# Routing of a mixture-of-experts step: a shorter VectorE chain, token factors by ScalarE, other slot groups

### What is the reference?

```python
lg1 = t @ rw1 + rb1                      # 4 expert groups
p_top, g_idx = top_k(softmax(lg1), 1)
lg2_sel = lg2[t, g_idx]                  # 4 experts of that group
v2, e_idx = top_k(lg2_sel, 2)
w2 = softmax(v2) * p_top
gates = sum(one_hot(g_idx * 4 + e_idx, 16) * w2)
out = sum over experts of down(silu(gate(t)) * up(t) * gates)
```

### What does the change do?

- Constants: GpSimd fills `prio` itself with four fills of one column each, ahead of everything else; VectorE waits for them (`con` at 4) before its first instruction. `io_f` and `tk_f` are made later, ahead of the wait for the totals.
- The rows past the last token are cleared once, in `ohg`, where they were cleared in both halves of `E`.
- `msk` is made by one instruction in place of four; both halves of `E`, of `pe_f` and of `posf` by one instruction each.
- The scan waits for a new semaphore `tot_mm` behind `psT` alone. The triangle holds -1 on and below its diagonal, so that `upto` plus `psR` is the rank, and the subtraction of `psT` falls away. Prefix sums by one scan over 16 columns; two conversions go into their neighbours.
- `SLOT_TILES` has 5, 5, 4 and 3 tiles (before 5, 4, 4 and 4). In the first three groups VectorE signals behind `J`, the columns (now in `A[:, 0]`) and the gated columns; ScalarE multiplies `A[:, 0]` by the token numbers, one instruction for each tile, and signals `rows_ok`, for which TensorE waits. The last group stays with VectorE.

```diff
NCOL = 52
-SLOT_TILES = ((0, 5), (5, 9), (9, 13), (13, 17))
+SLOT_TILES = ((0, 5), (5, 10), (10, 14), (14, 17))
 def routing(k, a, h2_d, lg, R, W):
...
         n_f = sb("n_f", [P, NE])
-        pz = sb("pz", [P, 2, 2 * NE])
+        pz = sb("pz", [P, 2, NE])
         pe_f = sb("pe_f", [P, 2, NT, NE])
...
             "flag_mm")]
+        tot_mm, rows_ok = k.sem("r_tot_mm"), k.sem("r_rows_ok")
+        SCALED = len(SLOT_TILES) - 1
         def route_pool(pool):
+            for j in range(4):
+                pool.memset(prio[:, j:j + 1], float(4 - j)).then_inc(con, 1)
             pool.iota(io_i[:], [[1, P]], base=0, channel_multiplier=0).then_inc(con, 1)
...
             pool.memset(ones[:], 1.0).then_inc(con, 1)
-            pool.wait_ge(con, 3)
-            pool.affine_select(out=upper[:], in_=ones[:], compare_op=ALU.is_gt, fill=0.0, base=0,
+            pool.memset(upper[:], 0.0).then_inc(con, 1)
+            pool.wait_ge(con, 8)
+            pool.affine_select(out=upper[:], in_=upper[:], compare_op=ALU.is_gt, fill=-1.0, base=0,
                                pattern=[[1, P]], channel_multiplier=-1).then_inc(con, 1)
             pool.memset(keep[:], 1.0).then_inc(con, 1)
-            pool.memset(pz[:], 0.0).then_inc(con, 1)
-            pool.wait_ge(con, 5)
+            pool.wait_ge(con, 10)
             pool.memset(keep[:, :, 0:1], 0.0).then_inc(con, 1)
...
             act.copy(W.d_hi[:, 0], W.draw[:, 0]).then_inc(W.dhi, 1)
+            for j, (t0, t1) in enumerate(SLOT_TILES[:SCALED]):
+                act.wait_ge(slots_ready, j + 1)
+                for t in range(t0, t1):
+                    ins = act.activation(A[:, 0, t], A[:, 0, t], ACT.Copy, scale=tk_f[:, t:t + 1])
+                ins.then_inc(rows_ok, 1)
         def route_dve(dve):
...
-            def indices():
-                dve.wait_ge(con, 2)
-                cp(io_f[:], io_i[:])
-                ts(prio[:], io_f[:, 0:4], -1.0, 4.0, ALU.mult, ALU.add)
-            def first_max(oh_out, x, m, first=False):
+            def first_max(oh_out, x, m):
...
                 tt(key[:], x, b4(m), ALU.is_equal)
-                if first:
-                    indices()
                 tt(key[:], key[:], pr, ALU.mult)
...
             g4 = lg[:, :, 0:4]
-            first_max(ohg[:], g4, m1[:], True)
+            dve.wait_ge(con, 4)
+            first_max(ohg[:], g4, m1[:])
+            ch.link(dve.memset(ohg[TS:P, NT - 1, :], 0.0))
             dve.tensor_tensor(key[:], g4, b4(m1[:]), ALU.subtract).then_inc(mx, 1)
-            cp(tk_f[:], tk_i[:])
-            ch.link(dve.memset(tk_f[TS:P, NT - 1:NT], 0.0))
             dve.wait_ge(ex_done, 1)
...
             first_max(oh[:, 0], l2[:], v[:, 0, :])
-            ts(msk[:], oh[:, 0], -1.0, 1.0, ALU.mult, ALU.add)
-            tt(msk[:], msk[:], l2[:], ALU.mult)
-            ts(key[:], oh[:, 0], -3.0e38, None, ALU.mult)
-            tt(msk[:], msk[:], key[:], ALU.add)
+            ch.link(dve.scalar_tensor_tensor(out=msk[:], in0=oh[:, 0], scalar=-3.0e38, in1=l2[:],
+                                             op0=ALU.mult, op1=ALU.add))
             first_max(oh[:, 1], msk[:], v[:, 1, :])
             dve.tensor_tensor(v[:, 1, :], v[:, 1, :], v[:, 0, :], ALU.subtract).then_inc(mx, 1)
-            for i in range(2):
-                tt(E[:, i], ohg[:].unsqueeze(3).broadcast_to([P, NT, 4, 4]),
-                   oh[:, i].unsqueeze(2).broadcast_to([P, NT, 4, 4]), ALU.mult)
-                ch.link(dve.memset(E[TS:P, i, NT - 1:NT], 0.0))
+            tt(E[:], ohg[:].unsqueeze(1).unsqueeze(4).broadcast_to([P, 2, NT, 4, 4]),
+               oh[:].unsqueeze(3).broadcast_to([P, 2, NT, 4, 4]), ALU.mult)
             Ef = [E[:, i].rearrange("p t g e -> p t (g e)") for i in range(2)]
...
-            dve.wait_ge(con, 7)
-            dve.wait_ge(rank_mm, 1)
+            dve.wait_ge(con, 11)
+            cp(io_f[:], io_i[:])
+            cp(tk_f[:], tk_i[:])
+            ch.link(dve.memset(tk_f[TS:P, NT - 1:NT], 0.0))
+            dve.wait_ge(tot_mm, 1)
             flat = lambda x: x.rearrange("p e t -> p (e t)")
             ch.link(dve.tensor_tensor_scan(flat(upto[:]), flat(keep[:]), psT[:], 0.0, ALU.mult, ALU.add))
-            ts(n_f[:], upto[:, :, NT - 1], float(P - 1), None, ALU.add)
-            cp(n_i[:], n_f[:])
+            ts(n_i[:], upto[:, :, NT - 1], float(P - 1), None, ALU.add)
             ts(n_i[:], n_i[:], 7, None, ALU.arith_shift_right)
-            cp(n_f[:], n_i[:])
-            ts(n_f[:], n_f[:], 1.0, None, ALU.max)
-            cp(pz[:, 0, NE:], n_f[:])
-            for i in range(4):
-                tt(pz[:, 1 - i % 2, NE:], pz[:, i % 2, NE:], pz[:, i % 2, NE - 2 ** i:2 * NE - 2 ** i], ALU.add)
-            end_f, st_f = pz[:, 0, NE:], pz[:, 1, NE:]
+            ts(n_f[:], n_i[:], 1.0, None, ALU.max)
+            end_f, st_f = pz[:, 0, :], pz[:, 1, :]
+            ch.link(dve.tensor_tensor_scan(end_f, ones[:, 0:NE], n_f[:], 0.0, ALU.mult, ALU.add))
             tt(st_f, end_f, n_f[:], ALU.subtract)
             ts(n_f[:], st_f, float(P), None, ALU.mult)
-            tt(flat(base[:]), flat(upto[:]), psT[:], ALU.subtract)
-            tt(flat(base[:]), flat(base[:]), psR[:], ALU.add)
+            dve.wait_ge(rank_mm, 1)
+            tt(flat(base[:]), flat(upto[:]), psR[:], ALU.add)
             tt(base[:], base[:], n_f[:].unsqueeze(2).broadcast_to([P, NE, NT]), ALU.add)
-            for i in range(2):
-                tt(pe_f[:, i], Ef[i], base[:].rearrange("p e t -> p t e"), ALU.mult)
-                red(posf[:, :, i:i + 1].rearrange("p t a -> p (t a)"), pe_f[:, i], ALU.add)
+            tt(pe_f[:], E[:].rearrange("p a t g e -> p a t (g e)"),
+               base[:].rearrange("p e t -> p t e").unsqueeze(1).broadcast_to([P, 2, NT, NE]), ALU.mult)
+            red(posf[:].rearrange("p t a -> p a t"), pe_f[:], ALU.add)
             cp(pos_i[:], posf[:])
...
             cp(row_f[:], row_i[:])
-            for t0, t1 in SLOT_TILES:
+            for j, (t0, t1) in enumerate(SLOT_TILES):
                 n, r = t1 - t0, slice(t0, t1)
...
                 tt(J[:, r], b2(row_f[:], P), io_f[:].unsqueeze(1).unsqueeze(1).broadcast_to([P, n, 2, P]), ALU.is_equal)
-                tt(A[:, 1, r], b2(col_f[:], NCOL), io_f[:, 0:NCOL].unsqueeze(1).unsqueeze(1)
+                tt(A[:, 0, r], b2(col_f[:], NCOL), io_f[:, 0:NCOL].unsqueeze(1).unsqueeze(1)
                    .broadcast_to([P, n, 2, NCOL]), ALU.is_equal)
-                tt(A[:, 0, r], A[:, 1, r], tk_f[:, r].unsqueeze(2).unsqueeze(2).broadcast_to([P, n, 2, NCOL]), ALU.mult)
-                dve.tensor_tensor(A[:, 1, r], A[:, 1, r], b2(gt[:], NCOL), ALU.mult).then_inc(slots_ready, 1)
+                gated = dve.tensor_tensor(A[:, 1, r], A[:, 0, r], b2(gt[:], NCOL), ALU.mult)
+                if j < SCALED:
+                    gated.then_inc(slots_ready, 1)
+                else:
+                    ch.link(gated)
+                    dve.tensor_tensor(A[:, 0, r], A[:, 0, r], tk_f[:, r].unsqueeze(2).unsqueeze(2)
+                                      .broadcast_to([P, n, 2, NCOL]), ALU.mult).then_inc(slots_ready, 1)
...
             cp(R.tab[0:1, 1 + 2 * NCOL:], tl_f[:])
-            tt(own[:], pz[0:NE, :, NE:], k.ident[0:NE, 0:NE].unsqueeze(1).broadcast_to([NE, 2, NE]), ALU.mult)
+            tt(own[:], pz[0:NE], k.ident[0:NE, 0:NE].unsqueeze(1).broadcast_to([NE, 2, NE]), ALU.mult)
             red(own_c[:], own[:], ALU.add)
...
         def route_pe(pe):
-            pe.wait_ge(con, 4)
+            pe.wait_ge(con, 9)
             pe.wait_ge(choices, 1)
             Mf = M[:].rearrange("p t e -> p e t")
-            pe.matmul(psT[:], ones[:], Mf, start=True, stop=True)
+            pe.matmul(psT[:], ones[:], Mf, start=True, stop=True).then_inc(tot_mm, 1)
             pe.matmul(psR[:], upper[:], Mf, start=True, stop=True).then_inc(rank_mm, 1)
...
                 for j, (t0, _t1) in enumerate(SLOT_TILES):
-                    if t == t0:
+                    if t == t0 and j < SCALED:
+                        pe.wait_ge(rows_ok, j + 1)
+                    elif t == t0:
                         pe.wait_ge(slots_ready, j + 1)
...
```

### Where does the old version spend its time?

How to read it: one execution, slowest core, us unless ns; L and a number is a source line. 1 busy time by engine, 2 the same in 40 slices (tenths; PEclk the granted TensorE clock), 3 DMA queues, 4 the chain that set the end, 5 groups by cost and what they waited for, 6 DMA issues and landing times. The chain is left out here.

```text
span 1241.1 us, 18046 instructions
## 1 busy us (share of the span) xinstructions
PE 1049.5 (85%) x5428; PEld 798.2 (64%) x5429; DVE 755.6 (61%) x1234; ACT 514.4 (41%) x764; POOL 258.4 (21%) x319
## 2 busy tenths in 40 slices
PE   5599999997568999997999535999999999999910
PEld 3266676674446767786888424887778878778710
DVE  2746475750289983367887686555676555555336
ACT  2522333221152235444665313455655544445325
POOL 0025252534131000000000001233333332232210
PEclk9699999998779999998999857999999999999955
DMA  9814646474592549466766457698789878765479
GB/s 304 324 35 115 205 114 201 118 228 162 147 198 90 167 140 265 157 175 233 239 209 224 134 201 250 163 293 217 218 263 267 223 212 222 220 154 110 88 206 394
DMA packets 173443, 244.74 MB, mean 197 GB/s; under 512 B 70519, under 2 KB 130631, under 8 KB 170263
## 3 DMA queue, kind: packets, MB, share of 16 engines
q1 hardware_dynamic: 148617, 180.31, 45.6%
q0 software_dynamic: 12528, 45.62, 16.1%
q10 hardware_dynamic: 12246, 18.14, 4.2%
HBM read 167.79 MB, written 75.84 MB: 196 GB/s over the span
## 5 line engine op out<-in xcount | busy, mean ns | idle before, releaser
L120 PE MATMUL experts_psGU<-weights_we_hi,experts_x_hi 128*128 (+1 forms) x344 | 144.9, 421 | 8.2 <-DVE experts_x_lo L2344 6.5
L121 PE MATMUL experts_psGU<-weights_we_hi,experts_x_lo 128*128 (+1 forms) x344 | 137.6, 400 | 0.0
L122 PE MATMUL experts_psGU<-weights_we_lo,experts_x_hi 128*128 (+1 forms) x344 | 137.5, 400 | 0.0
L120 PE MATMUL front_psM<-front_hT_hi,front_w_hi 128*128 128x512 f32 x256 | 105.7, 413 | 0.0
L2241 POOL DMA_INDIRECT acc_d<-experts_o_sb,experts_to_col x43 | 72.7, 1690 | 150.3 <-issue 67.0
L121 PE MATMUL front_psM<-front_hT_hi,front_w_lo 128*128 128x512 f32 x256 | 100.4, 392 | 0.0
L122 PE MATMUL front_psM<-front_hT_lo,front_w_hi 128*128 128x512 f32 x256 | 100.1, 391 | 0.0
L120 PEld LDWEIGHTS experts_psGU<-weights_we_hi,experts_x_hi 128*128 128x128 f32 x344 | 65.7, 191 | 34.1 <-issue 19.3
L2344 DVE TENSOR_TENSOR experts_x_lo<-experts_psX,experts_x_hi 128x1024 fp32r<-128x1024 f32 x44 | 53.9, 1225 | 40.1 <-ACT experts_x_hi L2277 40.1
L2334 DVE TENSOR_TENSOR weights_we_lo<-weights_we_raw,weights_we_hi (+1 forms) x64 | 75.5, 1220 | 4.1 <-ACT weights_we_hi L2268 3.1
L122 PEld LDWEIGHTS experts_psGU<-weights_we_lo,experts_x_hi 128*128 128x128 f32 x344 | 65.6, 191 | 15.7
(11 more groups left out here) (441 smaller groups left out, 2442.0 us busy)
## 6 DMA issues: line engine op xcount, KB each, us to landing
front_raw<-in_w_ada SPq DMA_DIRECT2D x32, 512.0 KB, 4.0
weights_we_raw<-in_exp_w_gate SPq DMA_DIRECT2D x16, 1024.0 KB
weights_we_raw<-in_exp_w_up SPq DMA_DIRECT2D x16, 1024.0 KB
weights_wd_raw<-in_exp_w_down SPq DMA_DIRECT2D x16, 1024.0 KB, 13.2
front_raw<-in_w_ada SPq DMA_DIRECT2D x8, 1024.0 KB, 10.9
front_xraw<-in_x_prompt SPq DMA_DIRECT2D x4, 2048.0 KB, 10.0
part_d<-middle_ev ACTq DMA_DIRECT2D x16, 512.0 KB, 3.1
middle_xt<-in_x_prompt SPq DMA_DIRECT2D x16, 512.0 KB, 4.5
```

The source lines that it names most:

```text
L120: pe.matmul(out, l_hi, r_hi, start=start, stop=False)
L121: pe.matmul(out, l_lo, r_hi, start=False, stop=False)
L122: return pe.matmul(out, l_hi, r_lo, start=False, stop=stop)
```

### How fast was the old version?

| | us |
|---|---|
| median of three runs (lowest, highest) | 1243.48 (1240.98, 1244.09) |
| the profiled execution, its own time | 1243.06 |
| its span in the profile | 1241.1 |
| busy PE, DVE, ACT, POOL | 1049.5, 755.6, 514.4, 258.4 |

### Did it help?

The kernel needs nearly the same time, 0.29% less.

| | before | after |
|---|---|---|
| median of 20 runs, us (lowest, highest) | 1243.57 (1239.73, 1245.46) | 1239.65 (1235.11, 1242.55) |
| ratio, 95% interval | | 0.9971 [0.996, 0.9982] |
| span of the profiled execution | 1241.1 | 1238.8 |

The change makes the kernel 0.29% faster (0.18 to 0.40%), 3.6 us by the ratio, 3.9 by the medians; forecast were 4.5 us and a median of 1239.0. Whether it passes the 0.3% that the prediction named is open: a second set of ten runs gave 0.9966 [0.9954, 0.9978].

A forecast was written before the change was run, and what follows sets the result against it. VectorE's serial chain up to the copy of `R.idx` was taken as the bound. Its savings of 4.37 us to the first `J`, with TensorE then ending the slots, put the copy 4.5 us earlier: median 1239.0, range 1236.9 to 1241.6.

The forecast's parts named there:

- head, `msk`, `E` (to `M`): VectorE's first maximum through `M`: fewer links, fills included, and merged instructions save 0.17, 0.74 and 0.47 us.
- `M` to scan: VectorE between `M` and the scan, which waits for the totals: 1.97 us instead of 2.88, 0.91 saved.
- scan to first `J`: Counts and positions on VectorE: six links instead of twelve save 1.23 us, `base` 0.47, merged `pe_f` and `posf` 0.38.
- first `J` to copy: The slots up to the copy of `R.idx`: nearly nothing of VectorE's 2.1 us of saved slot work arrives.
- stage: From SyncE's first weight load behind the barrier to the copy of `R.idx`: copy forecast 4.5 us earlier.
- Rival E: `E`, `pe_f` and `posf`: merged instructions with up to four dimensions save nothing (0.47 + 0.38); 1239.9 us, chance 0.10.
- C: ScalarE's first slot group: the scaled copy needs another table, one load of 1283 ns on the path; 1240.3 us, chance 0.10.
- A: The forecast: VectorE 4.4 us earlier, TensorE ends the slots; 1239.0 us, between 1238.0 and 1240.1, chance 0.55.
- B: Slots: TensorE's clock is up early and it keeps up, copy 6.1 us earlier; 1237.4 us, chance 0.18.
- a rise one microsecond either way: TensorE's clock in the slots, taken to rise after 4.8 us: a microsecond later costs 0.47 us, part of A's bounds.

The follow-up runs named there:

- Experiment 6: Changed kernel with VectorE's wait for the `prio` fills moved to the product that reads them: first `J` at 15.46 us, stage 30.76, one whole-kernel run 1236.31.
- 1: Changed kernel with the slots as before, groups of 5, 4, 4 and 4 all by VectorE: stage 30.76 us, ratio to the kernel before 0.9974.
- 2: Kernel before with the slot edits only: stage 34.46 us, ratio to the kernel before 1.0004.
- 5: Changed kernel with 34 unread TensorE matmuls between the ranks and the slots: stage 28.96 us, ratio to the kernel before 0.995.
- 8: Changed kernel profiled once more, unedited: first `J` at 15.90 us, stage 30.77.
- 4: Changed kernel with 17 unread TensorE matmuls between the ranks and the slots: `J` to copy 14.90 us, ratio to the kernel before 0.9966.
- 3: Changed kernel with slot groups of 3, 4, 5 and 5 tiles: stage 29.93 us, ratio to the kernel before 0.9961.
- 9: Changed kernel with 34 unread matmuls ahead of the slots, 18 in each of two later gaps, and the later `prio` wait: stage 28.50 us, ratio to before 0.9931.
- 10: 9 with weights of experts 0 and 1 reported before expert 2's are queued, and idle matmuls of 22, 8 and 6 in later gaps: ratio to before 0.9909.
- 7: Changed kernel with expert 0's down weights loaded last of the six first loads: stage 32.24 us, one whole-kernel run 1240.73.

### Why was the prediction right?

Step by step, predicted against measured gain in us:

| step | predicted | measured |
|---|---|---|
| head, `msk`, `E` (to `M`) | 0.17 + 0.74 + 0.47 = 1.38 | 1.17 |
| `M` to scan | 0.91 | 0.88 |
| scan to first `J` | 1.23 + 0.47 + 0.38 = 2.08 | 2.08 |
| first `J` to copy | 0.1 | 0.13 |
| stage | 4.5 | 4.26 |

- The head is the one term off, by 0.2: the fills were priced at 0.27 from four fills at the kernel's start without a signal each. Here they come in pairs and cost 0.49 (0.53 less the 0.04 of before), inside the bounds. Experiment 6 gave 0.43 of it back on the chain.
- The merged instructions saved what was forecast: `E` 0.46 us (0.47 forecast), `pe_f` and `posf` together 0.37 (0.38). Rival E is out.
- ScalarE's five rows took 1.47 us (1.34 forecast), with no table load: C is out. The estimate of 1.46 us from the figures of the Trainium skill (ScalarE: Activation LUTs, What ACT_TABLE_LOAD costs) was the nearer one.
- That TensorE becomes the bound and the slot edits bring next to nothing (A against B) is shown by 1, 2 and 5: 0.14 us and 0.42 us for the edits, at two moments of the rise, and 1.7 us more as soon as the clock is up. The edits can also lose. With VectorE alone J to copy is 14.86, before and in 1, though the clock rose 4.8 and 5.6 us after the start (in 1 the window from 737.0 to 737.5 has 0.67). With them it was 14.46, 14.73, 14.87, 14.90 and 15.30 (2, after, 8, 4, 6), longer the later the rise, because TensorE starts 4.51 us behind the first `J` where it started 3.75 behind before.
- The moment of the rise was taken as 4.8 us from two rows that agreed. Over the runs it lies between 3.8 and 6.5, so "a rise one microsecond either way" was too narrow for A. By 0.47 per microsecond it moves the stage by up to 1.3 us, a third of the gain. That the profile of the changed kernel had its rise at 4.95, so near to 4.8, is luck; at the 6.13 of experiment 6 the gain of its stage would have been 3.7 us. The Trainium skill (TensorE: Matmul & The Clock Gate, part 1 on the clock gate) says that the number of matmuls at the lower level differs from run to run of the same kernel. The two profiles of the changed kernel agree with it weakly, 4.95 and 5.23 us to the rise; the wider spread is that between kernels.
- That a microsecond of the stage is one of the kernel holds within the intervals: 4.26 us against 3.6 (2.2 to 5.0). By their stages 1, 2, 3 and 5 would have ratios of 0.9967, 0.9997, 0.9960 and 0.9952, each inside its interval. The interval of the change itself reaches 1.4 us to either side, so that the forecast median is met to 0.65 us is in part luck.

### What carries over to other kernels?

Before work is taken off an engine, ask who would end the stage next, and at which clock that engine works there: here 2.1 us of VectorE's slot work were worth 0.1, and in other profiles between 0.4 and -0.4, because TensorE was about to be last. Idle gaps ahead of a burst can be filled with matmuls nobody reads, if they reach close enough to it: ahead of the slots 0.8 to 1.5 us of idling kept the clock up (5, 9, 10), 5.2 us did not (4), and after 2.17 us it fell within the next products (10). Work put behind another wait in an engine's list inherits that wait, as 7 shows.

### What did the runs show that was not expected?

The moment at which TensorE's clock rises in an unbroken burst differed from 3.79 to 6.51 us between runs, and twice it took away what an edit had gained in that one execution, half of it in 3 and all of it in 6. Whether the moment is chance or follows from the edits is not shown. Four one-column fills on GpSimd with a signal each came in pairs 0.36 us apart, four without signals at the kernel's start within 0.09 us; whether the signals are the reason was not tried. And after the clock had risen, 5.2 us of idling were enough for it to be low again [experiment 4], while 1.4 us were not (5).
